# Six channel sums: tiles added on VectorE ahead of the sum on TensorE

## What was changed

The RMSNorm squares ahead of both mixers, both cross-attentions and the dense channel mixer, and `v` of the gMLP mixer, are added over the 8 channel tiles on VectorE, until one tile is left; the sum on TensorE then takes that tile alone. The other three sums (the squares of the gMLP LayerNorm and both sums of the convolution's LayerNorm) stay as they are. Part of the adds is made as the residual's tiles come (after the sixth), the others after the last square, or, in the first mixer, after the split behind the squares. `own` counts an instruction on a semaphore, and `own.settle(lag)` waits until all but the last `lag` of them have ended.

```diff
--- before.py
+++ after.py
@@ -174,7 +174,7 @@
 FEED = {n: 8 * i for i, n in enumerate(["mix0", "mixed", "xatt0", "ffn0", "mix1", "conv", "xatt1"])}
 XN = {n: 8 * i for i, n in enumerate(["mix0", "mixed", "conv"])}
 
-SQ = {n: i + 1 for i, n in enumerate(["mix0", "xatt0", "ffn0", "mix1", "xatt1"])}
+SQ = {n: i + 1 for i, n in enumerate(["mix0", "in_v", "xatt0", "ffn0", "mix1", "xatt1"])}
 
 
 class Own:
@@ -777,14 +777,14 @@
                 mm.then_inc(aux_ready, 1)
 
         product("k0", 3, mh[:, :, :], ml[:, :, :], start=1)
-        channel_sum("rms_mix0", sq, {0: [(sq_done, SQ["mix0"])]})
+        channel_sum("rms_mix0", sq, {0: [(sq_done, SQ["mix0"])]}, (0,))
         product("v0", 4, mh[:, :, :], ml[:, :, :], None, True)
         keys_turned(0)
         x_hi, x_lo = xh[:, :, :], xl[:, :, :]
 
         product("in_v", 4, x_hi, x_lo, (x_done, XW["mix0"]))
         product("in_u", 1, x_hi, x_lo)
-        channel_sum("ln_a0", vT, {0: [stage_out("in_v", 4)]})
+        channel_sum("ln_a0", sq, {0: [(sq_done, SQ["in_v"])]}, (0,))
         product("in_u", 2, x_hi, x_lo, start=1)
         channel_sum("ln_b0", sq, pairs(0))
         product("in_u", 1, x_hi, x_lo, start=3)
@@ -816,7 +816,7 @@
 
 
             product(stage, 1, x_hi, x_lo, (x_done, XW[tag]))
-            channel_sum("rms_" + tag, sq, {0: [(sq_done, SQ[tag])]})
+            channel_sum("rms_" + tag, sq, {0: [(sq_done, SQ[tag])]}, (0,))
             product(stage, count - 1, x_hi, x_lo, start=1)
 
         def attention(i):
@@ -841,7 +841,7 @@
                 mm.then_inc(aux_ready, 1)
 
             product(f"q{i}", 1, x_hi, x_lo, (x_done, XW[f"xatt{i}"]))
-            channel_sum(f"rms_xatt{i}", sq, {0: [(sq_done, SQ[f"xatt{i}"])]})
+            channel_sum(f"rms_xatt{i}", sq, {0: [(sq_done, SQ[f"xatt{i}"])]}, (0,))
             for h in range(HEADS - 1):
                 product(f"q{i}", 1, x_hi, x_lo, start=h + 1)
                 spread(h)
@@ -1566,10 +1566,24 @@
                 dve.tensor_tensor(hT[:, f, :], hT[:, f, :], piece_bank(n, o)[:, 0:T], ALU.add).then_inc(tile_out(n, o)[0], 1)
             dve.wait_ge(*tile_out(n, 1))
             if f < KT - 1 and n < FIRST["o1"]:
-                dve.tensor_tensor(sq[:, f - 1:f + 1, :], hT[:, f - 1:f + 1, :], hT[:, f - 1:f + 1, :], ALU.mult)
+                own(dve.tensor_tensor(sq[:, f - 1:f + 1, :], hT[:, f - 1:f + 1, :], hT[:, f - 1:f + 1, :], ALU.mult))
+                if f == 5:
+                    own.settle(1)
+                    own(dve.tensor_tensor(sq[:, 0:2, :], sq[:, 0:2, :], sq[:, 2:4, :], ALU.add))
 
         def last_square():
-            dve.tensor_tensor(sq[:, KT - 2:KT, :], hT[:, KT - 2:KT, :], hT[:, KT - 2:KT, :], ALU.mult).then_inc(sq_done, 1)
+
+            own(dve.tensor_tensor(sq[:, 6:8, :], hT[:, 6:8, :], hT[:, 6:8, :], ALU.mult))
+            own.settle(1)
+            own(dve.tensor_tensor(sq[:, 0:2, :], sq[:, 0:2, :], sq[:, 4:6, :], ALU.add))
+            own.settle()
+            own(dve.tensor_tensor(sq[:, 0:2, :], sq[:, 0:2, :], sq[:, 6:8, :], ALU.add))
+            fold()
+
+        def fold():
+
+            own.settle()
+            dve.tensor_tensor(sq[:, 0, :], sq[:, 0, :], sq[:, 1, :], ALU.add).then_inc(sq_done, 1)
 
         def residual_lo(row, tag):
 
@@ -1587,7 +1601,15 @@
         def square(before):
 
             dve.wait_ge(*before)
-            dve.tensor_tensor(sq[:, :, :], hT[:, :, :], hT[:, :, :], ALU.mult).then_inc(sq_done, 1)
+            own(dve.tensor_tensor(sq[:, :, :], hT[:, :, :], hT[:, :, :], ALU.mult))
+
+        def sum_squares():
+
+            own.settle()
+            own(dve.tensor_tensor(sq[:, 0:4, :], sq[:, 0:4, :], sq[:, 4:8, :], ALU.add))
+            own.settle()
+            own(dve.tensor_tensor(sq[:, 0:2, :], sq[:, 0:2, :], sq[:, 2:4, :], ALU.add))
+            fold()
 
         def inverse_root(job):
             dve.wait_ge(*job_out(job))
@@ -1681,13 +1703,27 @@
         square(job_out("x_t", KT - 1))
         job_copy("ws_0", 0, ws0, P, KT)
         split(2)
+        sum_squares()
         pieces("k0", 4, to_sbuf(kT, 0))
         rms_feed("mix0", "rms_mix0", V_MIX)
         pieces("v0", 4)
         dve.wait_ge(ld_wr, 16)
         dve.tensor_tensor(wr[:, :, :], wr[:, :, :], vecs[:, :, V_FFN + 1:V_FFN + 2].to_broadcast([P, KT, EXPERTS]),
                           ALU.mult).then_inc(wr_scaled, 1)
-        pieces("in_v", 4)
+        def add_v(n):
+
+            o = n - FIRST["in_v"]
+            for half in range(2):
+                dve.wait_ge(*tile_out(n, half))
+            if o == 1:
+                own(dve.tensor_tensor(sq[:, 0:2, :], vT[:, 0:2, :], vT[:, 2:4, :], ALU.add))
+            if o > 1:
+                own.settle()
+                own(dve.tensor_tensor(sq[:, 0:2, :], sq[:, 0:2, :], vT[:, 2 * o:2 * o + 2, :], ALU.add))
+            if o == 3:
+                fold()
+
+        pieces("in_v", 4, add_v)
         pieces("in_u", 1)
         layer_norm_a("ln_a0", vT)
         pieces("in_u", 2, start=1)
```

## The program it belongs to

```python
def rmsnorm(x, g):
    xf = x.astype(jnp.float32)
    y = xf * lax.rsqrt(jnp.mean(xf * xf, axis=-1, keepdims=True) + RMS_EPS)
    return (y * g.astype(jnp.float32)).astype(x.dtype)

def layernorm(x, g, b):
    xf = x.astype(jnp.float32)
    xc = xf - jnp.mean(xf, axis=-1, keepdims=True)
    var = jnp.mean(xc * xc, axis=-1, keepdims=True)
    y = xc * lax.rsqrt(var + LN_EPS) * g.astype(jnp.float32) + b.astype(jnp.float32)
    return y.astype(x.dtype)

def trunk(...):
    for i in range(DEPTH):
        hn = rmsnorm(h, norm_mix[i])
        ...                          # layer 0: gmlp_mixer, layer 1: conformer_conv
        h = h + mix
        h = h + cross_attention(rmsnorm(h, norm_xattn[i]), mem_k[i], mem_v[i], w_xq[i], w_xo[i])
        hn = rmsnorm(h, norm_ffn[i])
        ...                          # layer 0: swiglu, layer 1: moe_swiglu (top 2 of 8 experts)
    return rmsnorm(h, norm_final), conv_new, v_rows
```

## Where the time went without the edit

| what | value |
|---|---|
| time, median of 3 runs | 1782.11 us (1780.69 to 1782.38) |
| span of the profiled execution | 1778.5 us |
| TensorE matmul busy | 1696.1 us (95%) |
| VectorE busy | 1403.3 us (79%) |
| ScalarE busy | 1110.5 us (62%) |
| chain that ended last, by engine | PE 87%, DVE 9%, ACT 2%, issue 1%, DMA 1% |

### One profiled run, no edit

The page is one execution under the profiler, slowest core; times in us unless marked ns, Lnnn a source line. Parts: engine busy times, 40 slices in busy tenths (PEclk is TensorE's granted clock), DMA queues, the critical chain, the costliest instruction groups (busy, mean ns, idle before and its releaser), DMA issues.

```text
span 1778.5 us, 23527 instructions
## 1 busy us (share of the span) xinstructions
PE 1696.1 (95%) x9542; PEld 1458.2 (82%) x9542; DVE 1403.3 (79%) x1632; ACT 1110.5 (62%) x1163; POOL 90.6 (5%) x94
## 2 busy tenths in 40 slices
PE   7998989999999889879999999999999999999997
PEld 6988659999998787578888888888888888888875
DVE  6566856665579968447888988888889889888897
ACT  4543654443444457537777777777777777777775
POOL 1000110000001011100001000000010000000000
PEclk9999999999999999879999999999999999999999
DMA  9645854655652357448999999999999999999993
GB/s 328 221 144 178 286 190 154 190 171 172 221 169 95 123 189 269 169 143 306 374 369 380 375 372 384 369 378 381 368 379 377 369 386 371 376 383 370 377 384 142
DMA packets 286375, 505.92 MB, mean 284 GB/s; under 512 B 8294, under 2 KB 100806, under 8 KB 285716
## 3 DMA queue, kind: packets, MB, share of 16 engines
q1 hardware_dynamic: 271904, 449.41, 71.5%
q0 software_dynamic: 13856, 54.75, 8.4%
q10 hardware_dynamic: 500, 0.18, 0.0%
HBM read 491.93 MB, written 13.33 MB: 284 GB/s over the span
## 4 chain that ended last, share of the span: by engine, by line
PE 87%; DVE 9%; ACT 2%; issue 1%; DMA 1%; ACTq 0%; DVEq 0%; POOLq 0%
PE bank L1068 17%; PE bank L1070 17%; PE bank L1069 17%; PE bank L698 8%; PE bank L699 8%; PE bank L700 8%; DVE cv L1874 4%; PE bank L722 3%; DVE wlo L1532 1%; PE bank L714 1%; PE bank L829 1%; PE bank L886 1%; PE bank L878 1%; DVE kv L1739 1%; DVE wlo L1986 1%
## 5 line engine op out<-in xcount | busy, mean ns | idle before, releaser
L1986 DVE TENSOR_TENSOR wlo<-raw,whi 128x2048 fp32r<-128x2048 f32 x333 | 762.0, 2289 | 110.1 <-ACT whi L1430 109.1
L1430 ACT ACTIVATE whi<-raw 128x2048 fp32r<-128x2048 f32 x333 | 638.5, 1918 | 210.3 <-PE bank L1070 210.3
L1068 PE MATMUL bank<-whi,xeh 128*128 128x512 f32 x896 | 361.4, 403 | 1.8 <-DVE wlo L1986 1.2
L1070 PE MATMUL bank<-whi,xel 128*128 128x512 f32 x896 | 352.4, 393 | 0.0
L1069 PE MATMUL bank<-wlo,xeh 128*128 128x512 f32 x896 | 349.6, 390 | 0.0
L698 PE MATMUL bank<-xh,whi 128*128 128x264 f32 (+1 forms) x1056 | 307.1, 291 | 15.0 <-DVE xl L1603 8.0
L1532 DVE TENSOR_TENSOR wlo<-raw,whi 128x2048 fp32r<-128x2048 f32 (+1 forms) x93 | 211.7, 2276 | 126.4 <-ACT whi L1137 125.9
L699 PE MATMUL bank<-xl,whi 128*128 128x264 f32 (+1 forms) x1056 | 301.3, 285 | 0.0
L700 PE MATMUL bank<-xh,wlo 128*128 128x264 f32 (+1 forms) x1056 | 301.1, 285 | 0.0
L1137 ACT ACTIVATE whi<-raw 128x2048 fp32r<-128x2048 f32 (+1 forms) x93 | 175.8, 1890 | 138.4 <-PE bank L700 137.2
L698 PEld LDWEIGHTS bank<-xh,whi 128*128 128x128 f32 x1056 | 200.9, 190 | 17.7 <-issue 17.2
(11 more groups left out here) (324 smaller groups left out, 1872.6 us busy)
## 6 DMA issues: line engine op xcount, KB each, us to landing
raw<-in_moe_w_gate SPq DMA_DIRECT2D x112, 1024.0 KB, 6.2
raw<-in_moe_w_up SPq DMA_DIRECT2D x112, 1024.0 KB, 6.4
raw<-in_moe_w_down SPq DMA_DIRECT2D x112, 1024.0 KB, 6.5
kv<-in_cache_mem_k POOLq DMA_DIRECT2D x16, 1024.0 KB, 6.2
raw<-in_b_w_pw SPq DMA_DIRECT2D x12, 1024.0 KB, 5.2
raw<-in_ffn_w_gate SPq DMA_DIRECT2D x11, 1024.0 KB, 5.4
raw<-in_ffn_w_up SPq DMA_DIRECT2D x11, 1024.0 KB, 5.3
raw<-in_w_xk SPq DMA_DIRECT2D x8, 1024.0 KB, 8.7
```

The costliest lines, as they stand in the source:

```text
L1068: pe.matmul(y[:, :], x_hi, w_hi, start=starts, stop=False)
L1070: mm = pe.matmul(y[:, :], x_lo, w_hi, start=False, stop=stops)
L1430: act.activation(whi[:, n % SPLIT, :], raw[:, n % RAW, :], ACT.Copy).then_inc(hi_done, 1)
L1986: dve.tensor_tensor(wlo[:, n % SPLIT, :], raw[:, n % RAW, :], whi[:, n % SPLIT, :].bitcast(F32), ALU.subtract).then_inc(lo_done, 1)
```

## On the chip

New time over old: 0.9955, so close to no change.

The changed kernel takes 1773.39 us (median of 9 runs, 1768.69 to 1776.59) against 1780.75 us for the kernel before in the same comparisons (1777.22 to 1782.47). The ratio is 0.9955, with a 95% interval of 0.9947 to 0.9964. That is 8.0 us faster (0.0045 x 1780.75), half of the forecast 16.1 us.

What follows compares the result with a forecast made beforehand. The prediction took TensorE to bound the kernel where the change acts: six sums give 18.7 us, less 1.0 at the cross-attentions and 1.6 at the first sum, so 16.1 off 1782.1, giving 1766 us, range 1761 to 1772.

Steps and rivals of the forecast that it cites:

- The size of a sum: Six touched sums on TensorE: 16 passes at 0.2225 us become two, 3.56 to 0.445 us, saving 3.1 us each.
- The cross-attentions: Ahead of both cross-attentions: each sum saves 3.1 us on TensorE's path, less 0.5 us each, 1 us in all.
- a late split on VectorE: Before cross-attention: split slides from 172.37 to about 173.9, ends at 176.2, half a microsecond late; 0.5 us off each.
- The first mixer: First sum: VectorE's adds delay emptying the first key banks to 36.6 instead of 34; TensorE waits 1.6 us.
- the split behind the squares: First mixer: VectorE squares all tiles in 2.36 us from 28.7, then splits, to about 33.6.
- the other adds: Adds of v and those ahead of the two channel mixers fall into VectorE's idle time under a product.
- the lead is kept through the expert stage: Expert stage: nothing of the 16.1 us is lost later, since that stage starts from this chain.

## Afterwards

### Why the prediction was half right

**The outcome.** The change makes the kernel 8.0 us faster (ratio 0.9955, 0.9947 to 0.9964), because a sum of one tile holds TensorE 0.45 us where eight tiles held it 3.56, and three of the six sums, of v and of the squares ahead of the dense channel mixer and the convolution mixer, give 9.1 us by that; the sum of the first mixer loses 0.6, and the two of the cross-attentions give 0.6 together. It is not the 16 us forecast, mainly because in both cross-attentions the result of the sum is read by ScalarE, which is not ready: it rounds a weight piece (1.92 us) and loads a table (1.28 us) before it takes the root. These 3.2 us start with the sum and are nearly the 3.56 of the old one. Shown by turning ScalarE's order there: the changed kernel then takes 1767.12 us (ratio 0.9914), and each cross-attention gets 2.8 us shorter, while the same order in the kernel before is worth nothing (1.0004).

**The size of a sum: right.** Forecast 3.11 us of TensorE's time each, from passes that follow each other at 0.2225 us. The sums of v, of the dense channel mixer and of the convolution mixer moved the chain by 3.1, 3.1 and 2.9 us. The duration of one pass (386 ns) would have given 1.7 times as much.

**The cross-attentions: the step that failed most.** The prediction had all six sums on TensorE's path and took 3.1 us off for each of these two, less 0.5 for a late split on VectorE. Measured: 0.3 us in each layer, 35.36 to 35.08 us from the first rounded input to the last spread of queries. The split was not late: it ended at 173.2, and VectorE then idled 2.8 us for ScalarE's root, done at 176.0. The prediction followed the two engines of the diff, and left out the engine that reads the result. In the trace of before ScalarE's root had 0.29 us of idle time ahead of it, so that was all that a shorter sum could bring it forward; the row was there to be read (start us, duration us, engine, line):

```profile
174.81 1.91 ACT L1137 ACTIVATE whi<-raw 128x2048 fp32r<-128x2048 f32 x1 [2.47 <-PE bank L700]
176.74 1.28 ACT L1156 ACT_TABLE_LOAD   x1
178.31 0.48 ACT L1156 ACTIVATE stat<-bank,small 128x264 f32<-128x264 f32 x1 [0.29 <-PE bank L714]
```

In the dense channel mixer and the convolution mixer ScalarE has the same order and the same 0.29 us, and there it costs nothing, since TensorE goes on with the next product and needs no root for it: these two gave 3.1 and 2.9. In the cross-attentions TensorE's own spread of the queries, the product behind the next one, hangs on that root. After the change TensorE waited 1.7 us for it in each layer, and the first spread then took 4.6 us instead of 3.6 at a granted clock of 1.00: each of its four products needs four pieces that ScalarE makes, and the 16 took it 4.8 us. The two eat 2.7 of the 3.1 us. With the root ahead the wait is gone and the spread takes 3.6 us again.

On the load of the table: the page "ScalarE: Activation LUTs" of the Trainium skill, section "What ACT_TABLE_LOAD costs", puts it at 1283 ns and adds a drain of about 1380 ns to each switch. The 1.28 us of the trace agree with the first; of the second nothing is seen here, as the load starts 0.01 us after the rounding ends and the root 0.02 us after the load.

**The first mixer: right in kind, off in size.** Forecast: VectorE's adds hold up the copies that empty the first key banks, and TensorE waits 1.6 us. Measured: it waited 1.9 us, but 3.75 us were lost between the squares and the sum (21.05 against 17.30 us), more than the 3.11 that the sum saves. Of the remaining 1.85, 1.6 go with the granted clock, a mean of 0.79 in the 6 us around the wait where it had been 1.00: in the execution with ScalarE's order turned, with the same adds and the same wait, it stayed at 1.00, and the distance was 19.44 us. The forecast also had the split behind the squares end at 33.6, where it ends at 34.2 in the kernel before already. The term that was mis-sized is the wait: its 1.6 us were priced as idle time alone. With the adds moved behind the second key piece the distance is 17.29 us and the kernel takes 1769.29 us (ratio 0.9933).

The page "TensorE: Matmul & The Clock Gate" of the Trainium skill, section "Part 1: The HAM clock gate", says that an idle array is run at 1.2 GHz, half of its full clock. The trace of the changed kernel agrees in kind, with 0.79 as a mean over both levels; the other execution with the 1.9 us wait kept 1.00, so such a wait did not bring the clock down each time.

**The rest.** That the other adds fall into VectorE's idle time held, and that the lead is kept through the expert stage too: 8.30 us at its first matmul, 8.3 at the end. Failed terms: 4.7 us in the cross-attentions (5.2 forecast, 0.5 measured) and 2.1 in the first mixer (1.5 forecast, -0.6 measured). They turn 16.1 into 9.3 us, where the profiled pair shows 8.3; 0.6 of the difference is a later start of the first squares, behind the loads. The first of these is shown by runs on both sides of the change; for the second the trace shows the wait, and the intervals of the kernels with and without the early adds meet at 0.9947, so that what it costs in the median is less sure.

### What to carry to other kernels

Before shortening a result, look at who reads it, not only at who makes it. Where the next work of the bounding engine hangs on that reader, the reader's idle time just ahead of the read is the most that a shorter producer can give (0.29 us here, 0.3 measured); where it does not, as in the two mixers, the whole saving counts. What stands ahead of the read in the reader's program (here a rounding and a table load) then has to be moved too: the two edits gave 0.3 and 0.0 us of a cross-attention apart, and 3.1 together. And work handed to an engine with idle time on average goes into its order at one place; put it behind whatever another engine waits for there.

### What was not expected of the hardware

The same work runs at different granted clocks from one execution to the next, in stretches that no edit touches. The 32 passes of line 878 (fp32, 256 columns) took 7.19 us in the first cross-attention of the kernel before (granted clock 1.00) and 9.68 in the second (0.74); in the changed kernel 9.27 (0.77) and 7.19 (1.00). Ahead of them TensorE had each time, slow or not, waited 4.3 to 4.9 us for ScalarE and then done some small transposes. The chains of the kernel before and of the changed kernel, second layer:

```profile
721.53 9.68 PE bank L878 x32
```

```profile
715.40 7.19 PE bank L878 x32
```

These 2.5 us account for the 2.35 by which the lead of the changed kernel grows between the last spread and the experts. In the first layer 2.1 us go the other way, less 1.0 that it gains just ahead of them (there the kernel before had 0.76 to 0.78 and the changed one 1.00), and leave the 1.2 that it loses; no edit touches either stretch. It also goes with the spread of the times: the four of the nine runs of the changed kernel at a mean granted clock of 0.983 or 0.984 took 1768.69 to 1771.97 us, the five at 0.977 to 0.981 took 1773.39 to 1776.59. Of the 15 runs of the kernel before one was below 0.982. So a part of what the changed kernel falls short of the forecast goes with its clock; how much the change itself brings that on is not shown. One profile of each kernel is therefore compared stretch by stretch, and not by its end.
